# Hybrid encoder layer on one core: another order of the work before and inside the first weight pair

## What was changed

x comes in two transfers by columns, each with both row blocks, and the weights of the first pair are issued right behind them with no wait. The first pair is a plain one (V columns); the narrow one becomes the second, loaded slot by slot in 16 transfers. Row block 0 of x is squared and scaled on ScalarE, row block 1 on VectorE, and the last 512 columns of both are scaled on GpSimd. x is transposed by TensorE as it is, against the identity: four column tiles ahead of pair 0, the other twelve between its first six halves. Each tile leaves PSUM straight into `h_s` (high part ScalarE, low part VectorE). Of the parameters, only the norm's gain is loaded at first (on ScalarE's queue); the others are loaded by GpSimd after its scaling and are transposed in pair 8. The dt chain moves from pair 1 to pair 2.

```diff
@@ -281,8 +285,9 @@
 
         @block.sync
         def _(sp):
-            for s in range(2):
-                sp.dma_start(x_rows[:, s, :], x_view[:, s, :]).then_inc(x_in[s], 16)
+            for n in range(2):
+                at = slice(2 * WIDE * n, 2 * WIDE * n + 2 * WIDE)
+                sp.dma_start(x_rows[:, :, at], x_view[:, :, at]).then_inc(x_in[n], 16)
             win = w_in.rearrange("a (t p) c -> p (a t) c", p=P)
...
@@ -297,7 +302,8 @@
 
             def plain(w, m, c, u, s):
 
-                slot_free(u)
+                if not isinstance(u, int) or u >= 4:
+                    slot_free(u)
                 for k in (1, 0):
                     sp.dma_start(raw[:, s, 2 * k:2 * k + 2, :],
...
@@ -317,13 +323,15 @@
                                  w[:, 2 * m + k:2 * m + k + 1, bass.ds(c, WIDE)].rearrange("p a c -> p (a c)")).then_inc(
                                      raw_in[s], 16)
 
-            for s in range(2):
-                sp.wait_ge(x_in[s], 16)
-            for n, c in enumerate((KI0, KI0, DT0, KI0 + 64)):
-                sp.dma_start(raw[:, :, :, 64 * n:64 * n + 64].rearrange("p s t c -> p (s t) c"),
-                             win[:, :, c:c + 64]).then_inc(raw_in[n], 16)
-            u = 4
-            for c in ([V0, V0 + 256] + [QI0 + 256 * p for p in range(4)] + [K0, K0 + 256]):
+            for m in range(4):
+                plain(win, m, V0, m, m)
+            for m in range(4):
+                slot_free(4 + m)
+                for n, c in enumerate((KI0, KI0, DT0, KI0 + 64)):
+                    sp.dma_start(raw[:, m, :, 64 * n:64 * n + 64],
+                                 win[:, 4 * m:4 * m + 4, c:c + 64]).then_inc(raw_in[m], 16)
+            u = 8
+            for c in ([V0 + 256] + [QI0 + 256 * p for p in range(4)] + [K0, K0 + 256]):
                 for m in range(4):
                     plain(win, m, c, u + m, m)
...
@@ -385,6 +393,25 @@
                                pattern=[[1, P]], channel_multiplier=-1).then_inc(consts, 1)
 
 
+            pool.wait_ge(x_inv, 1)
+            for s in range(2):
+                pool.tensor_scalar(x_rows[:, s, 3 * X_CHUNK:D], x_rows[:, s, 3 * X_CHUNK:D], stat[:, 0, 10 + s:11 + s], None,
...
+            loads = 0
+            pool.dma_start(small[:, 0:1], dt_bias.rearrange("a h -> h a")).then_inc(small_in, 16)
+            pool.dma_start(small[:, 1:2], a_log.rearrange("a h -> h a")).then_inc(small_in, 16)
...
@@ -476,42 +490,58 @@
                 act.activation(tmp[:, n % 2, :], bank[b][:, 0:T], ACT.Copy).then_inc(main_out, 1)
 
 
-            for s in range(2):
-                act.wait_ge(x_in[s], 16)
-                act.activation(h_t[:, 8 * s:8 * s + 8, :].rearrange("p a t -> p (a t)"), x_rows[:, s, :],
-                               ACT.Square, accum_out=eps[:, 2 + s:3 + s]).then_inc(x_sq, 1)
-            act.wait_ge(x_sq, 2)
+            def x_scaled(q):
+
+                at = slice(X_CHUNK * q, X_CHUNK * q + X_CHUNK)
+                act.activation(x_rows[:, 0, at], x_rows[:, 0, at], ACT.Copy,
+                               scale=stat[:, 0, 10:11]).then_inc(xn_act, 1)
+
+            def h_hi_of(kt):
+
+                act.wait_ge(h_mm, kt + 1)
+                act.activation(h_s[:, kt, 0:T], bank[4 + kt % 4][:, 0:T], ACT.Copy,
+                               scale=col("mix_pre", kt)).then_inc(h_hi, 1)
+
             act.wait_ge(consts, 1)
-            act.activation(eps[:, 4:6], eps[:, 2:4], ACT.Sqrt, scale=1.0 / D, bias=eps[:, 0:1]).then_inc(x_rms, 1)
-
-            act.wait_ge(par_mm, 1)
-            act.activation(par[:, 0:512], bank[6][:], ACT.Copy).then_inc(par_out, 1)
-            act.wait_ge(par_mm, 2)
-            act.activation(par[:, 512:PAR_ROWS], bank[7][:, 0:PAR_ROWS - 512], ACT.Copy).then_inc(par_out, 1)
-            act.activation(par[:, 5 * P:PAR_COLS], bank[7][:, P:P + 32], ACT.Copy).then_inc(par_out, 1)
-            act.wait_ge(par_out, 3)
-            for slot in range(4):
-                act.wait_ge(raw_in[slot], 16)
-            for h in range(LEAD):
-                split(0, 0, h)
-            for kt in range(KT):
-                act.wait_ge(xt_mm, kt // 2 + 1)
-                act.activation(h_t[:, kt, :], bank[kt // 2][:, kt % 2 * T:kt % 2 * T + T], ACT.Copy,
-                               scale=col("mix_pre", kt)).then_inc(h_out, 1)
-
-
-            act.wait_ge(small_in, 32)
-            act.activation(small[:, 2:3], small[:, 1:2], ACT.Exp).then_inc(dt_step, 1)
+            act.activation(eps[:, 2:3], eps[:, 0:1], ACT.Sqrt)
+            for n in range(2):
+                act.wait_ge(x_in[n], 16)
+                act.activation(junk[:, 0, :], x_rows[:, 0, 2 * WIDE * n:2 * WIDE * n + 2 * WIDE], ACT.Square,
+                               accum_out=stat[:, 0, 2 * n:2 * n + 1]).then_inc(x_sq, 1)
+                if n == 0:
+                    act.wait_ge(mix_mm, 1)
+                    act.activation(par[:, 0:KT], bank[0][:, 0:KT], ACT.Copy).then_inc(mix_out, 1)
+                    act.wait_ge(x_sq, 1)
+            act.wait_ge(x_sums, 1)
+            act.activation(stat[:, 0, 8:10], stat[:, 0, 6:8], ACT.Sqrt, scale=1.0 / D, bias=eps[:, 0:1]).then_inc(x_rms, 1)
+            act.wait_ge(x_inv, 1)
+            x_scaled(0)
+            split(0, 0, 0)
+            act.wait_ge(mix_out, 1)
+            for kts, q, h in (((0, 1), 1, 1), ((2, 3), 2, 2), ((4, 5), None, None)):
+                for kt in kts:
+                    h_hi_of(kt)
+                if q is not None:
+                    x_scaled(q)
+                    split(0, 0, h)
+
+
             for p in range(9):
                 for j in range(8):
                     h = 8 * p + j
+                    if p == 0:
+                        for kt in H_TURNS[j]:
+                            h_hi_of(kt)
                     split(0, 0, h + LEAD)
-                    if p == 1 and j == 1:
+                    if p == 2 and j == 0:
+                        act.wait_ge(small_in, 32)
+                        act.activation(small[:, 2:3], small[:, 1:2], ACT.Exp).then_inc(dt_step, 1)
+                    if p == 2 and j == 1:
                         act.wait_ge(dt_step, 3)
                         act.activation(dtv[:, 1, :], dtv[:, 0, :], ACT.Abs).then_inc(dt_step, 1)
                         act.wait_ge(dt_step, 4)
                         act.activation(dtv[:, 2, :], dtv[:, 1, :], ACT.Exp, scale=-1.0).then_inc(dt_step, 1)
-                    if p == 1 and j == 3:
+                    if p == 2 and j == 3:
                         act.wait_ge(dt_step, 6)
                         act.activation(dtv[:, 4, :], dtv[:, 3, :], ACT.Ln).then_inc(dt_step, 1)
...
@@ -520,6 +550,11 @@
                         if c >= 2:
                             act.wait_ge(scored, c - 1)
                         act.activation(rel[:, c % 2, :], bank[5 + c % 2][:, 0:3 * P], ACT.Relu).then_inc(misc_read, 1)
+                    if p == 8 and j == 2:
+                        act.wait_ge(par_mm, 1)
+                        act.activation(par[:, KT:4 * P], bank[6][:, KT:4 * P], ACT.Copy)
+                        act.activation(par[:, 4 * P:PAR_ROWS], bank[7][:, 0:PAR_ROWS - 4 * P], ACT.Copy)
+                        act.activation(par[:, 5 * P:PAR_COLS], bank[7][:, P:P + 32], ACT.Copy).then_inc(par_out, 1)
                 for t in range(2):
                     main_copy(0, 0, 0, 8 * p + 7, 2 * p + t, 2 * ((p + 1) % 2) + t)
             with act.Fori(0, 4) as i:
...
@@ -794,31 +829,41 @@
                 dve.tensor_tensor(dst, bank[b][:, T:2 * T], tmp[:, n % 2, :], ALU.add).then_inc(tile_out, 1)
 
 
-            dve.wait_ge(consts, 1)
+            def x_scaled(q):
+
+                at = slice(X_CHUNK * q, X_CHUNK * q + X_CHUNK)
+                dve.tensor_scalar(x_rows[:, 1, at], x_rows[:, 1, at], stat[:, 0, 11:12], None,
+                                  ALU.mult).then_inc(xn_dve, 1)
+
+            def h_lo_of(kt):
+
+                dve.wait_ge(h_hi, kt + 1)
+                dve.scalar_tensor_tensor(out=h_s[:, kt, T:2 * T], in0=bank[4 + kt % 4][:, 0:T], scalar=col("mix_pre", kt),
+                                         in1=h_s[:, kt, 0:T].bitcast(F32), op0=ALU.mult, op1=ALU.subtract).then_inc(h_split, 1)
+
+            for n in range(2):
+                at = slice(2 * WIDE * n, 2 * WIDE * n + 2 * WIDE)
+                dve.wait_ge(x_in[n], 16)
+                if n:
+                    linked()
+                link(dve.tensor_tensor_reduce(out=junk[:, 1, :], in0=x_rows[:, 1, at], in1=x_rows[:, 1, at], scale=1.0,
+                                              scalar=0.0, op0=ALU.mult, op1=ALU.add,
+                                              accum_out=stat[:, 0, 2 * n + 1:2 * n + 2]))
+            linked()
+            dve.wait_ge(x_sq, 2)
+            dve.tensor_tensor(stat[:, 0, 6:8], stat[:, 0, 0:2], stat[:, 0, 2:4], ALU.add).then_inc(x_sums, 1)
             dve.wait_ge(x_rms, 1)
-            link(dve.reciprocal(eps[:, 6:8], eps[:, 4:6]))
-            linked()
```

(159 more changed lines are left out.)

## The program it belongs to

```python
def rmsnorm(x, g):
    x32 = x.astype(jnp.float32)
    y = x32 * lax.rsqrt(jnp.mean(x32 * x32, axis=-1, keepdims=True) + EPS)
    return (y * g.astype(jnp.float32)).astype(x.dtype)
...
    h = rmsnorm(x, norm_mix_pre[l])
    proj = h @ w_in[l]
    z, xbc, dt_raw, q, k, v, q_idx, k_idx, w_idx, gate_logits = split_in_proj(proj)
...   # SSD branch, sparse attention branch, gates, mixing projection, conv FFN
```

## Baseline

| what | value |
|---|---|
| time, median of 3 runs | 1862.48 us (1861.41 to 1871.59) |
| the profiled execution: its own time, its span | 1875.17 us, 1873.5 us |
| PE, DVE, ACT busy | 97%, 70%, 60% of the span |
| chain that ended last: PE, DVE, ACT | 91%, 3%, 3% |
| one square of 2048 columns on ACT (L481) | 1902 ns |
| one w_hi on ACT (L469), one w_lo on DVE (L788), 512 columns | 629 ns, 698 ns |
| one evacuation of 256 columns with a scale on ACT (L716), its low part on DVE (L1196) | 474 ns, 483 ns |
| granted TensorE clock, mean | 0.993 |
| data moved | 183 GB/s over the span |

### Profiler output for the unedited kernel

How to read it: one execution, slowest core, us unless ns; L and a number is a source line. 1 busy time by engine, 2 the same in 40 slices (tenths; PEclk the granted TensorE clock), 3 DMA queues, 4 the chain that set the end, 5 groups by cost and what they waited for, 6 DMA issues and landing times.

```text
span 1873.5 us, 36281 instructions
## 1 busy us (share of the span) xinstructions
PE 1826.6 (97%) x10162; PEld 1561.3 (83%) x10162; DVE 1307.8 (70%) x2520; ACT 1117.3 (60%) x2219; POOL 76.1 (4%) x137
## 2 busy tenths in 40 slices
PE   6999999999999999999999999997999999999997
PEld 5888888888888888888888888886888888887886
DVE  4766687887888788777765666655677777775554
ACT  5555566666666666677755555545666666664543
POOL 0000000110010010111100000000000000000000
PEclk9999999999999999999999999999999999999999
DMA  6656656656665665566665555665466666665664
GB/s 168 209 160 186 184 175 185 191 175 182 190 190 175 183 192 159 176 180 188 181 194 187 180 190 184 200 230 182 136 188 181 185 187 188 189 180 175 188 199 145
DMA packets 403019, 342.80 MB, mean 183 GB/s; under 512 B 28864, under 2 KB 373520, under 8 KB 402208
## 3 DMA queue, kind: packets, MB, share of 16 engines
q1 hardware_dynamic: 397792, 325.14, 58.3%
q0 software_dynamic: 4192, 16.85, 2.8%
q10 hardware_dynamic: 992, 0.30, 0.1%
HBM read 340.04 MB, written 2.16 MB: 183 GB/s over the span
## 4 chain that ended last, share of the span: by engine, by line
PE 91%; DVE 3%; ACT 3%; issue 2%; ACTq 1%; DVEq 0%
PE bank L1291 49%; PE bank L1293 24%; PE bank L1304 14%; PE bank L1309 4%; ACT w_hi L469 1%; DVE cc L956 1%; PE bank L1417 0%; DVE xc L967 0%; DVE w_lo L788 0%; ACT mix_junk L710 0%; ACT h_t L499 0%; ACTq L455 0%; DVE upad L794 0%; DVE out_t L1279 0%; ACT cc L558 0%
## 5 line engine op out<-in xcount | busy, mean ns | idle before, releaser
L788 DVE TENSOR_TENSOR w_lo<-raw,w_hi 128x512 fp32r<-128x512 f32 x1224 | 845.3, 698 | 453.3 <-ACT w_hi L469 442.9
L469 ACT ACTIVATE w_hi<-raw 128x512 fp32r<-128x512 f32 x1224 | 759.6, 629 | 448.6 <-PE bank L1293 321.9
L1291 PE MATMUL bank<-h_s,w_hi 128*128 128x512 f32 x2336 | 840.2, 403 | 1.8 <-ACT h_t L499 1.7
L1293 PE MATMUL bank<-h_s,w_lo 128*128 128x256 f32 x2336 | 654.6, 280 | 0.0
L1291 PEld LDWEIGHTS bank<-h_s,w_hi 128*128 128x128 f32 x2336 | 438.8, 188 | 113.1 <-issue 5.8
L1291 PE MATMUL bank<-o_s,w_hi 128*128 128x512 f32 x1280 | 453.5, 399 | 0.0
L1293 PEld LDWEIGHTS bank<-h_s,w_lo 128*128 128x128 f32 x2336 | 441.1, 189 | 0.6
L1293 PE MATMUL bank<-o_s,w_lo 128*128 128x256 f32 x1280 | 359.5, 281 | 0.0
L1291 PEld LDWEIGHTS bank<-o_s,w_hi 128*128 128x128 f32 x1280 | 240.6, 188 | 59.8
L1293 PEld LDWEIGHTS bank<-o_s,w_lo 128*128 128x128 f32 x1280 | 241.8, 189 | 0.0
L1291 PE MATMUL bank<-y_s,w_hi 128*128 128x512 f32 x512 | 181.2, 399 | 0.0
(11 more groups left out here) (187 smaller groups left out, 1182.3 us busy)
## 6 DMA issues: line engine op xcount, KB each, us to landing
raw<-in_w_in SPq DMA_DIRECT2D x576, 256.0 KB, 3.0
raw<-in_w_up SPq DMA_DIRECT2D x256, 256.0 KB, 3.2
raw<-in_w_ssm_out SPq DMA_DIRECT2D x128, 256.0 KB, 3.0
raw<-in_w_down SPq DMA_DIRECT2D x128, 256.0 KB, 3.3
raw<-in_w_attn_out SPq DMA_DIRECT2D x64, 256.0 KB, 2.9
raw<-in_w_mix_out SPq DMA_DIRECT2D x64, 256.0 KB, 3.5
cs_rows<-cs_dram POOLq DMA_DIRECT2D x16, 512.0 KB, 5.0
cs_rows<-cs_dram POOLq DMA_DIRECT2D x16, 256.0 KB, 6.0
```

The costliest lines, as they stand in the source:

```text
L469: act.activation(w_hi[:, c % 4, :, :], raw[:, slot, 2 * m:2 * m + 2, :], ACT.Copy).then_inc(hi_done, 1)
L788: dve.tensor_tensor(w_lo[:, c % 4, :, :], raw[:, (c // 2) % 4, 2 * (c % 2):2 * (c % 2) + 2, :], w_hi[:, c % 4, :, :].bitcast(F32), ALU.sub ...
L1291: pe.matmul(bank[b][:], w_hi[:, w[0], w[1], w[2]], src[:, k0 + k, :], start=start and k == 0, stop=False, skip_group_check=True)
L1293: last = pe.matmul(bank[b][:, T:2 * T], w_lo[:, w[0], w[1], w[2]], src[:, k0 + k, 0:T], start=False, stop=True, skip_group_check=True)
```

## Timing with the edit

About level: a run takes 0.34% less time than it did.

| what | before | after |
|---|---|---|
| time, median of 21 runs each | 1862.58 us | 1855.78 us |
| lowest to highest | 1860.19 to 1871.59 | 1853.33 to 1862.64 |
| ratio of the times | 1 | 0.9966, 95% interval 0.9955 to 0.9976 |
| the profiled execution: its own time, its span | 1875.17, 1873.5 us | 1855.52, 1853.6 us |
| PE busy | 97% | 98% |

The kernel is faster by 6.8 us, or 0.34% by the ratio. The two profiled spans differ by 20 us, which the timed runs do not repeat.

A forecast was written before the change was run, and what follows sets the result against it. The prediction took the kernel as bound by TensorE (97% busy). Pair 0 begins about 14.7 us earlier, less 2.1 for transposes, 1.5 stall and 0.6 parameters: 10.5 us gained, 1852 us forecast, range 1847 to 1860.

The forecast's parts named there:

- a gain at the beginning is kept: Whole kernel: bound by TensorE, 97% busy, so what TensorE gains at the beginning should be kept to the end.
- x there at about 8.7 us: Start of the kernel: the loads of x take at most 7.4 us, so x is there at about 8.7.
- The steps behind it: Before pair 0: squares end near 10.0 us, reciprocal 10.8, scaling 11.4, then split, evacuations, low part; pair 0 begins near 13.8.
- the first half: Pair 0 on TensorE: a half without transposes was taken as 1.41 us.
- The interleaving: Pair 0: four transposes cost 0.35 us and a half without them is 1.41, so six halves give back 2.1 us.
- The stall: Pair 0, ahead of halves 1 and 2: ScalarE's three scalings and splits between the first tiles cost 1.5 us.
- The parameters: Pair 8: the parameter transposes inside it add 0.6 us.
- The rival: Narrow second pair: 16 short-piece transfers land late, ring empty through several pairs; 13 us of waits, 1865 us; slower 0.06.
- the likeliest class: Total time: faster by over 0.5%, chance 0.60; within 0.5% had 0.34, slower by over 0.5% 0.06.

## Review

### Why the prediction was right in direction and too large in size

**That a gain at the beginning is kept.** The forecast was that TensorE, busy 97% of the span, keeps what it gains at the start. It did: the kernel is faster by 6.8 us (1862.58 to 1855.78, 95% interval of the ratio 0.9955 to 0.9976), and the lead over the kernel before was 8.7 us at the end of the first weight pair, pair 0 (ScalarE's first copy at 31.53 instead of 40.24) and 7.7 us at the end of the ninth (last K tile at 134.0 instead of 141.7).

**The main cause.** The kernel is faster because TensorE begins its weight matmuls at 15.62 us instead of 28.54, and gives back only a part of these 12.9 us. Three parts of the change were undone alone and priced by the copy behind the first pair. Transposing all sixteen tiles of x ahead of the pair, instead of twelve of them between its halves, made it 3.1 us later. Issuing the fifteen small parameter loads from ScalarE at the start made it 2.1 us later. Holding the first weights until x had landed made it 1.3 us later. With 3.1 and 2.1 counted, 3.5 of the 8.7 us are left. They hold the weights' 1.3, the squares on two engines (root at 12.10 instead of 15.43) and the tiles split straight out of PSUM, less what the column transfers cost. This division is a rough one: single undoings need not add up, and the squares and the direct split were not undone alone.

**The step that failed: x there at about 8.7 us.** The forecast took 7.4 us for the loads of x from the kernel before, where each moved one row block. The change moves half of the columns of both blocks in each, and these landed at 8.0 and 10.58 us. Holding back the weights left that all but unchanged (issue to landing 7.0 and 9.0 us, against 7.1 and 9.2). With x by row blocks and the weights still right behind, it took 5.0 and 7.1. So the shape of the transfer is the cause. The steps behind it were sized well in total: from the landing of x to the first matmul the forecast had 5.1 us, and it took 5.0 (10.58 to 15.62). So the first matmul came at 15.62 instead of 13.8. With row blocks it came 0.84 us earlier, though VectorE then took both of its squares in a row, and the first copy 1.56 us earlier.

**A term that was missing: TensorE's clock.** The forecast gave the first half 1.41 us. It took 2.73, with steps of 0.64 us between 512-column matmuls instead of 0.35, that is at the lower of the clock's two levels (1.2 and 2.4 GHz); TensorE had done one small transpose in the 13.4 us before its transposes of x. With 12 products of the identity with itself, which nothing reads, ahead of these transposes, the first half took 1.52 us and the first copy came 1.8 us earlier, 0.2 of it because x landed earlier. That gain is read from one trace; the timed runs do not resolve it (ratio to the kernel before 0.9965 with the products, 0.9966 without). Before the change the slow stretch lay in the transposes of x, sixteen records in 3.78 us and the next 48 in 6.33 (timeline of the kernel before):

```profile
16.57 3.78 PE L1309 MATMUL bank<-diag,x_rows 128*128 128x128 f32 x16 [4.35 <-DVE diag L802]
...
20.52 6.33 PE L1309 MATMUL bank<-diag,x_rows 128*128 128x128 f32 x48
```

The forecast put the clock at nothing, though these durations were there to be read. The column of the granted clock does not show it. It stands at 1.00 over the slow steps of the kernel after, third value from the end:

```profile
13.40:18.40 5.00, 4.74 (x17) 3.96 (x18) 4.40 (x9) 4.29 (x9) 5.00 (x7) 1.00 0.38 119
```

The Trainium skill, page "TensorE: Matmul & The Clock Gate", Part 1, section "What's actually happening", says: "the default state is throttled, and activity releases the throttle". The two runs with products ahead, 12 and 26, agree with it: steps of 0.35 us where the changed kernel has 0.64. The section "Seeing it yourself" of the same part of the Trainium skill warns that the trace's clock events can be unreliable, and the 1.00 over steps of 0.64 us fits that.

**The interleaving.** The forecast had the transposes between the halves of pair 0 give back 2.1 us, and a stall of TensorE behind ScalarE, ahead of its second and third half, 1.5 more, together 3.6. The lead fell by 4.2 us in pair 0, from 12.9 to 8.7. That the transposes give back a part was right. They cost 2.9 us, 0.70 behind the first half and 0.44 behind each of the next five (a half with four transposes takes 1.85 us where the forecast needed 1.76). The stall did not occur: the second half with its transposes took 1.85 us like the later ones, and with TensorE at full speed from the start the first took 1.96 and the second 1.88. It was luck that the slow first half, 1.3 us too long, stood in its place with nearly the same size.

**The parameters.** The transposes of the small parameters inside pair 8 were put at 0.6 us. From 123.72 to 124.49 they take 0.77 us, and the lead fell by 0.9 in this pair.

**The rival.** The forecast's way to a slower kernel was that the weights of the narrow second pair, in 16 transfers of short pieces, land late and leave TensorE waiting. They did not: the lead was 8.7 us at the end of pair 0 and 8.6 at the end of pair 7 (first K tile at 121.7 instead of 130.3).

**Sum.** Forecast 10.5 us. The late x takes 1.8 from it, the transposes 0.8, and the parameters 0.3; the slow first half in place of the stall gives 0.2 back. That leaves 7.8 against a lead of 7.7 in the trace. The timed runs show 6.8; the remaining 0.9 is less than two executions of one kernel differ by, and stays unexplained. The range from 1847 to 1860 held the time; the likeliest class, faster by over 0.5%, did not occur.

### What to carry to other kernels

When a prologue is shortened, its slow matmuls no longer hide: read TensorE's speed from the steps between matmuls, and if the first useful ones are slow, let it do products that nothing reads and that end just before its first operand is ready. In the traces, 12 such products gained 1.8 us and 26, which ran too long, lost 1.7. Price the loads that head the chain with the shape that they will have, not with the time of another shape. Keep small loads off the queue of an engine whose first real work heads the chain.

### What the runs showed of the hardware that was not expected

The two transfers of x have 1 MB each, 128 partitions, one queue. With pieces of 8 KB, one to a partition, the core moved data at 408 GB/s between 4 and 8 us, and with pieces of 4 KB, two to a partition, at 302. Weights were queued behind x in both; with the weights held back and x in pieces of 4 KB it was 296. Why the second are slower was not tried.

The FFN's up-projection took one of two durations in kernels whose code for it is the same. First and last of its 64 scaled copies on ScalarE, for the kernel before, the kernel after, and the one with the weights waiting:

```profile
L726 ACT ACTIVATE fcc<-fpad,par x64: 589/598/604, 1333.5 to 1684.4; 128x256 f32<-128x256 f32 x64
```

```profile
L761 ACT ACTIVATE fcc<-fpad,par x64: 591/598/606, 1320.1 to 1664.4; 128x256 f32<-128x256 f32 x64
```

```profile
L763 ACT ACTIVATE fcc<-fpad,par x64: 590/598/604, 1322.0 to 1672.9; 128x256 f32<-128x256 f32 x64
```

These are 350.9, 344.3 and 350.9 us. Over all eight profiled executions it was 344.3 four times (the changed kernel, and with 26 products, 12 products and row blocks) and 350.9 four times. The four with 344.3 took 1853.1 to 1857.7 us as a whole, the four with 350.9 took 1864.1 to 1875.2. The 6.6 us between the durations are as large as the effect under study, and about the distance at which the runs of one kernel lie in two groups (1853.3 to 1856.3 and 1860.2 to 1862.6 for the kernel after). So it seems that one kernel can take either, but each has a single profiled execution, and that is not shown. The kernel before also spent 244.6 us between its first and last gate, where the changed one and all six edited ones spent 239.8 or 239.9; whether that is the kernel or this one execution, its single trace cannot tell. What makes a stage fall into one or the other was not tried.
